# A transformer block on eight cores of a Trainium2: order of FFN one's evacuations, attention without the V product, order of FFN two's end

## The chip, the cores and the metric

The kernel runs on the eight cores of one Trainium2 chip, each with a program of its own over its share of the work. The metric is device microseconds of the slowest core, as the median over runs. Cores 0 to 3 are one die, 4 to 7 the other.

## The reference, cut to what matters

One layer over 1024 latent and 256 context tokens of width 1024, all in float32: a SwiGLU FFN, then attention (8 heads) beside gated linear attention (GLA, 4 heads), then a second SwiGLU FFN. Every part has a norm ahead, a norm behind and an adaLN modulation.

```python
def ffn_sublayer(x, g_pre, g_post, shift, scale, gate, w_in, w_out):
    h = modulate(rmsnorm(x, g_pre), shift, scale)
    a, b = jnp.split(h @ w_in, 2, axis=-1)            # w_in 1024 x 5632
    y = (jax.nn.silu(a) * b) @ w_out                  # w_out 2816 x 1024
    return x + 0.5 * gate[:, None, :] * rmsnorm(y, g_post)
...
    kv = (rmsnorm(kv_a[..., :128], p["mla_kv_norm"]) @ p["mla_w_kvb"]).reshape(b, t, 8, 64 + 64)
    k_nope, v = kv[..., :64], kv[..., 64:]
...
    s = jnp.einsum('bqhd,bkhd->bhqk', q, k) * 96 ** -0.5
    probs = jax.nn.softmax(s, axis=-1)
    mla = jnp.einsum('bhqk,bkhd->bqhd', probs, v)
```

So V is a product of the same normed vector of 128 numbers per token (here kvn) with a weight of 128 x 512, and a head's output is probs · (kvn · Wv).

## The kernel before, in words

**FFN one** is divided by hidden columns: a core holds 1280 tokens and its share of the 2816. In rounds n = 0 to 21 it makes the two halves of the hidden layer in turn (even rounds the gate's half, whose SiLU ScalarE makes, odd rounds the value's half). Rounds 2 to 21 multiply the latent 1024 x 1024 block with seven products over sums of blocks (`product`, 744), and the 256 context tokens in two plain products (`context_product`, 763). Every matrix is split into a high part `hi` and a remainder `lo`, both fp32r, and each product is three matmuls (`split3`, 59 to 63: hi·hi, lo·hi, hi·lo). The sums of blocks are made by GpSimd and VectorE, ScalarE writes `s_hi` (`s_high`, 707) and VectorE the remainder `s_lo` (`s_low`, L720), eight of them per round, into a ring of five.

TensorE's order (`first_tensor`, 779) is: products 0 to 2, context block of tile 0, products 3 to 6, context block of tile 1. Context blocks write bank 7. In an even round the first one waits until VectorE has read the odd round's bank 7:

```python
            elif n % 2:
                pe.wait_ge(silu_s, 5 * (n // 2 + 1))
            else:
                pe.wait_ge(uo_s, 5 * (n // 2))
```

`first_vector` (981) writes VectorE's order by hand. `c11`, `u2`, `u4`, `c12`, `u3`, `c22`, `c21` put the seven products together (`plus`, L983), `times` (L997) multiplies value by gate in odd rounds, `times_ctx` (L1002) does that for the context block, and `u_turn` (827, its operation is L841) makes the four differences that FFN one's second product needs; the result goes to DRAM and is split again there. Between these stand `ada_unit`s (375, L359), each a piece of the 80 of the adaLN product, which wait for a transfer of weights on SP's queue. After round 21 the second product starts with steps whose activations are `y_high` (1255, ScalarE) and `y_low` (1266, L1274 and L1277, VectorE).

**Attention and GLA** on a core's own 128 queries come from one list of steps, `STEPS` (1490), which each engine walks in order: TensorE in `second_tensor` (1796), ScalarE in `second_scalar` (2100), VectorE in `second_vector` (2407). A step claims a PSUM bank (`claim`, 1554) or four (`wide_claim`, 1583), given out in turn. `K` makes K^T of two heads at 1280 keys (L1973), `V` ten tiles of V (L1965), `s` the scores of a head (L1986), `max` and `exp` the softmax numerator, `t` turns it in ten transposes (L1994), `pv` multiplies the turned tiles with `v_f` (L2006) and VectorE scales the result into `mix` (L2632). `o` is GLA's output (L1932, L1934, L2574), `wo` splits the weights of the output projection, `mT` turns `mix` (L2012). The loads of FFN two's weights (`g1_load`, `g2_load`) stand in SP's order, `second_sync` (1711).

**FFN two** works on the core's own 128 tokens in 11 groups of 256 hidden columns. `hidden2` (2052) makes a group, ScalarE its SiLU, VectorE the product (`gated`, 2715, L2720), `turn2` (2066, L2072) transposes it in two, `u2_high` and `u2_low` split it, and `project2` (2075) adds 12 matmuls of 512 columns into banks 6 and 7. The weights' high part goes to `g2_hi`, which holds two groups: `g2_high(g)` (2344) waits until `project2(g - 2)` is done. Behind the last product ScalarE loads a table (2390), makes the sum of squares over 1024 columns (L2391) and the root, VectorE multiplies by the gain (2736) and adds the residual (2738), and SP stores 512 KB.

## Time and profile before

| | us |
|---|---|
| median of 3 runs | 1324.45 (1321.6 to 1434.49) |
| profiled execution | 1329.1 |
| its span (core 7, the slowest) | 1327.3 |
| spans of cores 0 to 7 | 1314.9, 1318.4, 1317.6, 1327.0, 1312.0, 1319.7, 1314.6, 1327.3 |
| TensorE busy (core 7) | 1255.0, 95% |
| TensorE weight loads, beside the matmuls | 1025.9, 77% |
| VectorE busy | 919.7, 69% |
| ScalarE busy | 541.1, 41% |
| GpSimd busy | 250.4, 19% |

The span is the time from the first to the last instruction of a core in the profiled execution; the execution's own time lies 1.8 us above it. TensorE's busy time counts the matmuls as the profile models them, so its 95% says that it rarely idles for long, not that nothing can be won. Stages by the profiled core: FFN one's rounds to about 655 us, its second product, the norms, the mixed projection and GLA to about 1120, attention to about 1196, output projection and FFN two to the end.

### The profile page before, as it was taken

Reading aid. Unit: us, or ns where it says so; the run is one execution under the profiler, and the core shown is the slowest. Engines: PE = TensorE matmul, PEld = TensorE weight load, DVE = VectorE, ACT = ScalarE, POOL = GpSimd, SP = SyncE. Lnnn points to the kernel's source line nnn. Section 1 sums busy time; section 2 is a strip of 40 time slices with the busy share of each in tenths; the row PEclk is TensorE's granted clock in tenths of the full one; section 3 lists DMA queues with packets and bytes.
Section 4 is the critical chain, followed back from the end, with each engine's and each line's share of the span. In section 5 each row is a group of like instructions: output and inputs, shape, how many; then the busy total and the mean of one; then the engine's idle time right before and its main releaser. Section 6 shows DMA issues by size and latency. Waiting matters only on the chain.

```text
span 1327.3 us, 17125 instructions; the slowest of 8 cores (1312.0 to 1327.3 us)
## 1 busy us (share of the span) xinstructions
PE 1255.0 (95%) x6327; PEld 1025.9 (77%) x6327; DVE 919.7 (69%) x1360; ACT 541.1 (41%) x843; POOL 250.4 (19%) x363
## 2 busy tenths in 40 slices
PE   7699899999999999999999999999989999997996
PEld 2378788888888888888788888799678887675885
DVE  2768587977887888887756566887772343456884
ACT  3364123223123222222355454464562434446773
POOL 0035334333333334343200110000002100000000
PEclk9899899999999999999999999999999999997998
DMA  8522766766766756766798775486530000347991
GB/s 267 187 80 84 233 208 197 245 198 177 250 181 211 225 188 206 226 211 206 239 291 273 235 230 172 150 259 199 175 94 18 1 17 1 126 167 278 298 343 41
DMA packets 93989, 245.04 MB, mean 185 GB/s; under 512 B 11441, under 2 KB 25169, under 8 KB 90961
## 3 DMA queue, kind: packets, MB, share of 16 engines
q1 hardware_dynamic: 86162, 220.86, 51.9%
q0 software_dynamic: 7744, 23.08, 5.8%
q8 instruction: 51, 0.84, 0.3%
q14 instruction: 32, 0.26, 0.1%
HBM read 205.87 MB, written 38.03 MB: 184 GB/s over the span
## 4 chain that ended last, share of the span: by engine, by line
PE 55%; DVE 20%; DMA 14%; issue 6%; ACT 4%; SPq 0%; DVEq 0%; ACTq 0%
PE bank L61 15%; PE bank L62 15%; PE bank L63 15%; DMA ada_w<-in_w_ada 11%; DVE ada_w L359 4%; DVE s_lo L720 3%; DVE u_f L983 3%; DVE comb L705 2%; PE bank L615 2%; PE bank L1986 1%; DMA x<-in_x_t 1%; DVE v L997 1%; DMA shift_w<-in_w_shift 1%; PE bank L465 1%; PE bank L2006 1%
## 5 line engine op out<-in xcount | busy, mean ns | idle before, releaser
L61 PE MATMUL bank<-b_hi,s_hi 128*128 128x512 f32 x624 | 249.9, 400 | 8.6 <-DVE s_lo L720 4.7
L62 PE MATMUL bank<-b_lo,s_hi 128*128 128x512 f32 x624 | 245.0, 393 | 0.0
L63 PE MATMUL bank<-b_hi,s_lo 128*128 128x512 f32 x624 | 244.3, 391 | 0.0
L61 PEld LDWEIGHTS bank<-b_hi,s_hi 128*128 128x128 f32 x624 | 118.3, 190 | 36.7 <-DVE s_lo L720 7.1
L63 PEld LDWEIGHTS bank<-b_hi,s_lo 128*128 128x128 f32 x624 | 118.2, 189 | 25.3
L62 PEld LDWEIGHTS bank<-b_lo,s_hi 128*128 128x128 f32 x624 | 118.3, 190 | 23.9 <-issue 1.7
L359 DVE CUSTOM_DVE_ANT_0 ada_w<-ada_w,cond_context 128x1024 f32<-128x1024 f32 x80 | 99.5, 1244 | 45.9 <-DMA ada_w<-in_w_ada 45.7
L61 PE MATMUL bank<-yu_hi,yw_hi 128*128 128x512 f32 x308 | 121.4, 394 | 4.3 <-DVE yu_lo L1277 4.1
L62 PE MATMUL bank<-yu_lo,yw_hi 128*128 128x512 f32 x308 | 120.4, 391 | 0.0
L63 PE MATMUL bank<-yu_hi,yw_lo 128*128 128x512 f32 x308 | 120.3, 391 | 0.0
L61 PE MATMUL bank<-bc_hi,s_hi 128*128 128x256 f32 x352 | 101.0, 287 | 11.7 <-DVE v L1002 9.0
L885 POOL DMA_DIRECT2D w2s<-in_f_out x88 | 62.2, 711 | 242.2 <-DMA w_s<-w2s 161.8
L62 PE MATMUL bank<-bc_lo,s_hi 128*128 128x256 f32 x352 | 100.3, 285 | 0.0
L63 PE MATMUL bank<-bc_hi,s_lo 128*128 128x256 f32 x352 | 100.3, 285 | 0.0
L1274 DVE TENSOR_TENSOR yw_lo<-yw_raw,yw_hi 128x512 fp32r<-128x512 f32 x77 | 55.0, 714 | 58.7 <-ACT yw_hi L1262 58.6
L715 ACT ACTIVATE s_hi<-comb 128x512 fp32r<-128x512 f32 x80 | 47.9, 623 | 104.2 <-PE bank L63 85.7
L720 DVE TENSOR_TENSOR s_lo<-comb,s_hi 128x512 fp32r<-128x512 f32 x80 | 55.6, 715 | 44.4 <-ACT s_hi L715 44.3
L922 ACT ACTIVATE v<-v 128x512 f32<-128x512 f32 x40 | 25.3, 632 | 145.3 <-DVE v L983 145.3
L61 PEld LDWEIGHTS bank<-bc_hi,s_hi 128*128 128x128 f32 x352 | 68.0, 193 | 17.2 <-DVE v L1002 12.4
L1262 ACT ACTIVATE yw_hi<-yw_raw 128x512 fp32r<-128x512 f32 x77 | 48.5, 630 | 66.5 <-DMA yw_raw<-in_f_out 35.3
L2398 DVE TENSOR_TENSOR g_lo<-g_raw,g_hi 128x2048 fp32r<-128x2048 f32 (+1 forms) x44 | 74.6, 1750 | 1.2 <-ACT g_hi L2102 1.1
L2102 ACT ACTIVATE g_hi<-g_raw 128x2048 fp32r<-128x2048 f32 x33 | 61.9, 1913 | 26.7 <-PE bank L63 26.7
(330 smaller groups left out, 2784.9 us busy)
## 6 DMA issues: line engine op xcount, KB each, us to landing
ada_w<-in_w_ada SPq DMA_DIRECT2D x80, 512.0 KB, 4.5
w_raw<-in_f_in SPq DMA_DIRECT2D x44, 512.0 KB, 6.2
g_raw<-in_f_in SPq DMA_DIRECT2D x11, 2048.0 KB, 13.6
yu_raw<-u_op SPq DMA_DIRECT2D x77, 256.0 KB, 4.0
w2s<-in_f_out POOLq DMA_DIRECT2D x88, 128.0 KB, 4.0
w_s<-w2s POOLq DMA_DIRECT2D x44, 256.0 KB, 4.2
u_op<-v SPq DMA_DIRECT2D x44, 256.0 KB, 4.9
yw_raw<-w_s SPq DMA_DIRECT2D x44, 256.0 KB, 3.1
```

The lines of the kernel that those rows point to most:

```text
L61: pe.matmul(acc, w[0], x[0], start=start, stop=False)
L62: pe.matmul(acc, w[0], x[1], start=False, stop=False)
L63: return pe.matmul(acc, w[1], x[0], start=False, stop=stop)
L359: dve.tensor_tensor_reduce(out=junk, in0=w, in1=by, scale=1.0, scalar=0.0, op0=ALU.mult, op1=ALU.add, accum_out=out).then_inc(ada_mul, 1)
L715: act.activation(s_hi[g % RING][:, :, :], s_source(n, e), ACT.Copy).then_inc(s_hi_s, 1)
L720: dve.tensor_tensor(s_lo[g % RING][:, :, :], s_source(n, e), s_hi[g % RING][:, :, :].bitcast(F32), ALU.subtract)\
L885: pool.dma_start(w2s[:, a], f1_out[2 * p + a].rearrange("p (h m) -> p h m", h=2)[:, :, x * P:(x + 1) * P])\
L983: dve.tensor_tensor(out, a, bank[:, b], ALU.add).then_inc(u_s, 1)
L1262: act.activation(yw_hi[t][:, :], yw_raw[t][:, :], ACT.Copy).then_inc(s_hi_s, 1)
L1274: dve.tensor_tensor(yw_lo[t][:, :], yw_raw[t][:, :], yw_hi[t][:, :].bitcast(F32), ALU.subtract)\
L2102: return act.activation(dst, src, ACT.Copy)
L2398: return dve.tensor_tensor(dst, src, hi.bitcast(F32), ALU.subtract)
```

## The change

Three parts. **FFN one:** in an odd round VectorE now multiplies the context block of the same round (`times_ctx(n)`) behind `c21`, ahead of the turned rows 1 to 3; before, it did so at the start of the next round, with turned rows 1 and 2 ahead of `c21`. The last adaLN unit moves from round 21 to behind the last `u_low`, and `times_ctx(21)` ahead of `y_low(2)`. **Attention:** the ten products of V and `v_f` are gone. `kvn` is turned once in ten transposes (steps `kt` 0 to 2), `pv` now gives kvn^T · probs^T (128 x 128, ten matmuls with 128 columns of moving data instead of 64), ScalarE copies it to `o_kv`, and a new step `mv` multiplies that with the head's 64 columns of Wv; VectorE scales `mv`. `o` stands ahead of `t` 0. **FFN two:** the last group's high weights get a room of their own, `g2_last`; `turn2(10)` stands behind `project2(9)`; `project2_last` makes column half 0 (bank 6) in full ahead of half 1; the last norm, the residual and the store go by halves.

```diff
@@ memory
-        v_f = put("v_f", [P, TILES, BANK], F32, at=kb(72))
+        kv_t = put("kv_t", [P, TILES, P], F32, at=kb(84))
+        o_kv = put("o_kv", [P, 2, P], F32)
+        g2_last = put("g2_last", [P, 2, D], F32R, at=kb(88))
@@ first_vector
                 def unit(i):
-                    if (n, i) in UNIT_AT:
+                    if UNIT_AT.get((n, i), LAST_UNIT) < LAST_UNIT:
                         ada_unit(dve, UNIT_AT[n, i])
-                if value:
-                    times_ctx(n - 1)
+                if n == 2:
+                    times_ctx(1)
                 s_low(dve, n, 3)
...
                     s_low(dve, n + 1, 2)
-                if not value:
-                    u_turn(dve, n, 1)
-                    u_turn(dve, n, 2)
                 c21(n)
                 if not value:
-                    u_turn(dve, n, 3)
-            y_low(dve, 2)
-            times_ctx(H - 1)
+                    times_ctx(n)
+                    for i in range(1, 4):
+                        u_turn(dve, n, i)
+            y_low(dve, 2)
             y_low(dve, 3)
             u_low(dve, H - 1)
+            ada_unit(dve, LAST_UNIT)
@@ STEPS
-            many("E", 8, 9) + [("K", 0)] + many("V", 0, 1) + [("s", 0)] + many("V", 2, 3) +
-            [("max", 0), ("exp", 0), ("S", 2)] + many("V", 4, 5) +
-            [("s", 1)] + many("V", 6, 7) + [("max", 1), ("exp", 1), ("K", 1)] + many("V", 8, 9) + [("t", 0), ("o", 0)] +
-            [x for h in range(2, HEADS) for x in [("s", h), ("max", h)] +
+            many("E", 8, 9) + [("K", 0)] + many("kt", 0, 1, 2) + [("s", 0), ("max", 0), ("exp", 0), ("S", 2)] +
+            [("s", 1), ("max", 1), ("exp", 1), ("K", 1), ("o", 0), ("t", 0)] +
+            [x for h in range(2, HEADS) for x in [("s", h), ("max", h)] + ([("mv", h - 3)] if h > 2 else []) +
...
-            [("t", HEADS - 1), ("pv", HEADS - 2), ("wo", 0), ("wo", 1), ("pv", HEADS - 1), ("g1", 0), ("mT", 0),
+            [("t", HEADS - 1), ("mv", HEADS - 3), ("pv", HEADS - 2), ("wo", 0), ("wo", 1), ("pv", HEADS - 1),
+             ("mv", HEADS - 2), ("mv", HEADS - 1), ("g1", 0), ("mT", 0),
@@ second_sync
             g1_load(2)
+            full(sp, ("mv", HEADS - 1))
             g1_load(3)
...
-            sp.wait_ge(own_sum, 4)
-            sp.dma_start(out, h_tok[:, :]).then_inc(stored, 16)
+            for c in range(2):
+                x = slice(c * BANK, (c + 1) * BANK)
+                sp.wait_ge(own_sum, 4 + c)
+                sp.dma_start(out[:, x], h_tok[:, x]).then_inc(stored, 16)
@@ second_tensor
-                pe.matmul(acc, kvn_f[:, t * P:(t + 1) * P], wkv[:, BANK:], start=True, stop=True)\
-                    .then_inc(b_full(("V", t)), 1)
+                for j, t in enumerate(range(4 * i, min(4 * i + 4, TILES))):
+                    last = pe.transpose(acc[:, j * P:(j + 1) * P], kvn_f[:, t * P:(t + 1) * P], ident)
+                last.then_inc(b_full(("kt", i)), 1)
...
-                    last = pe.matmul(acc[:, 0:VD], p_t[h % 2][:, t * P:(t + 1) * P], v_f[:, t, x], start=t == 0,
+                    last = pe.matmul(acc[:, 0:P], kv_t[:, t], p_t[h % 2][:, t * P:(t + 1) * P], start=t == 0,
...
+            def mv(h):
+                acc = claim(pe, ("mv", h))
+                freed(pe, ("pv", h))
+                pe.matmul(acc[:, 0:VD], o_kv[:, h % 2], wkv[:, BANK + h * VD:BANK + (h + 1) * VD], start=True, stop=True)\
+                    .then_inc(b_full(("mv", h)), 1)
...
+            def project2_last():
+                g = GROUPS - 1
+                pe.wait_ge(u2_lo_s, g + 1)
+                pe.wait_ge(g2_lo_s, 2 * g + 2)
+                for c, done in ((0, y2_half), (1, y2_mm)):
+                    x = slice(c * BANK, (c + 1) * BANK)
+                    for i in range(2):
+                        last = split3(pe, bank[:, 6 + c], (u2_hi[:, g % 2, i], u2_lo[:, g % 2, i]),
+                                      (g2_last[:, i, x], g2_lo[g % G_SLOTS][:, i, x]), False, i == 1)
+                    last.then_inc(done, 1)
...
+            project2(GROUPS - 2)
             turn2(GROUPS - 1)
-            project2(GROUPS - 2)
-            project2(GROUPS - 1)
+            project2_last()
@@ second_scalar (kt 0 and 2 here, kt 1 on VectorE)
+            def pv(h):
+                src = full(act, ("pv", h))
+                if h >= 2:
+                    full(act, ("mv", h - 2))
+                copy(o_kv[:, h % 2], src[:, 0:P]).then_inc(b_free(("pv", h)), 1)
...
-                if g >= 2:
+                if g == GROUPS - 1:
+                    act.wait_ge(h2_mm, G_SLOTS * 2)
+                elif g >= 2:
                     act.wait_ge(y2_mm, g - 1)
...
-            act.activation(sq_junk[:, :], y, ACT.Square, accum_out=stat("y2")).then_inc(own_sq, 1)
-            act.wait_ge(own_sq, 2)
-            root("y2", D).then_inc(own_root, 1)
+            act.preload_act_table_set(EXP_LN)
+            first, both = stat("y2"), stat("y2", 1)
+            act.wait_ge(y2_half, 1)
+            act.activation(sq_junk[:, 0:BANK], bank[:, 6], ACT.Square, accum_out=first).then_inc(own_sq, 1)
+            act.wait_ge(own_sq, 2)
+            link(act, "act", act.activation(first, first, ACT.Identity, bias=eps[:, :], scale=1.0 / D))
+            act.wait_ge(y2_mm, GROUPS)
+            act.activation(sq_junk[:, BANK:], bank[:, 7], ACT.Square, accum_out=both).then_inc(own_sq, 1)
+            act.wait_ge(own_sq, 3)
+            link(act, "act", act.activation(both, both, ACT.Ln, bias=first, scale=1.0 / D))
+            act.activation(both, both, ACT.Exp, scale=-0.5).then_inc(own_root, 1)
@@ second_vector: tmp, then h_tok, each in two halves behind own_sq c + 2 and own_root 3
```

VectorE, end of an odd round in the middle of FFN one, before: L841 is a turned row, L983 `c21`, L997 its product with the gate, L1002 the context block, L720 a remainder of the next round.

```order
L841 TENSOR_TENSOR v<-v 128x512
L841 TENSOR_TENSOR gt_f<-v,u_f 128x512
L983 TENSOR_TENSOR u_f<-u_f,bank 128x512
L997 TENSOR_TENSOR v<-v,u_f 128x512
L841 TENSOR_TENSOR u_f<-v,gt_f 128x512
L1002 TENSOR_TENSOR v<-v,bank 128x2x256
L720 TENSOR_TENSOR s_lo_102<-comb,s_hi_97 128x512
L720 TENSOR_TENSOR s_lo_103<-comb,s_hi_98 128x512
```

And after (the same lines are L844, L986, L1000, L1005 and L723):

```order
L986 TENSOR_TENSOR u_f<-u_f,bank 128x512
L1000 TENSOR_TENSOR v<-v,u_f 128x512
L1005 TENSOR_TENSOR v<-v,bank 128x2x256
L844 TENSOR_TENSOR v<-v 128x512
L844 TENSOR_TENSOR gt_f<-v,u_f 128x512
L844 TENSOR_TENSOR u_f<-v,gt_f 128x512
L723 TENSOR_TENSOR s_lo_102<-comb,s_hi_97 128x512
L723 TENSOR_TENSOR s_lo_103<-comb,s_hi_98 128x512
```

The context block moved ahead of all three turned rows, and the next round's first remainder still stands directly behind the same six operations.

TensorE, attention from the first K to behind the third, before: `wkv,kvn_f` is V (L1965), `kvn_f,wkv` K, `k_f,q_f` scores, `kv_ring,kd` GLA's state.

```order
L1973 MATMUL bank<-kvn_f,wkv 128x512 x2
L1973 MATMUL bank<-kvn_f,wkv 128x256
L1965 MATMUL bank<-wkv,kvn_f 128x512 x2
L1986 MATMUL bank<-k_f,q_f 128x512 x2
L1986 MATMUL bank<-k_f,q_f 128x256
L1965 MATMUL bank<-wkv,kvn_f 128x512 x2
L1919 MATMUL bank<-kv_ring,kd 128x128 x8
L1965 MATMUL bank<-wkv,kvn_f 128x512 x2
L1986 MATMUL bank<-k_f,q_f 128x512 x2
L1986 MATMUL bank<-k_f,q_f 128x256
L1965 MATMUL bank<-wkv,kvn_f 128x512 x2
```

And after: L1970 is the transposes of `kvn`, L1937 the first matmul of `o`.

```order
L1978 MATMUL bank<-kvn_f,wkv 128x512 x2
L1978 MATMUL bank<-kvn_f,wkv 128x256
L1970 MATMUL bank<-const_sb,kvn_f 128x128 x10
L1991 MATMUL bank<-k_f,q_f 128x512 x2
L1991 MATMUL bank<-k_f,q_f 128x256
L1924 MATMUL bank<-kv_ring,kd 128x128 x8
L1991 MATMUL bank<-k_f,q_f 128x512 x2
L1991 MATMUL bank<-k_f,q_f 128x256
L1978 MATMUL bank<-kvn_f,wkv 128x512 x2
L1978 MATMUL bank<-kvn_f,wkv 128x256
L1937 MATMUL bank<-kv_own,attn 128x128
```

All ten tiles of V went out, ten transposes stand behind the first K, and `o` follows the second K.

TensorE, end of FFN two, before: the transposes of the last group (L2072) stand ahead of the products with group 9's weights (`g_lo_311`); `g_lo_312` is group 10.

```order
L61 MATMUL bank<-g_hi,u_hi 128x512
L62 MATMUL bank<-g_lo_310,u_hi 128x512
L63 MATMUL bank<-g_hi,u_lo 128x512
L2072 MATMUL bank<-const_sb,u_317 128x128 x2
L61 MATMUL bank<-g_hi,u_hi 128x512
L62 MATMUL bank<-g_lo_311,u_hi 128x512
L63 MATMUL bank<-g_hi,u_lo 128x512
```

And after (here `g_lo_312` is group 9, `g_lo_313` and `g_last` group 10, L2082 the transposes):

```order
L61 MATMUL bank<-g_hi,u_hi 128x512
L62 MATMUL bank<-g_lo_312,u_hi 128x512
L63 MATMUL bank<-g_hi,u_lo 128x512
L2082 MATMUL bank<-const_sb,u_319 128x128 x2
L61 MATMUL bank<-g_last,u_hi 128x512
L62 MATMUL bank<-g_lo_313,u_hi 128x512
L63 MATMUL bank<-g_last,u_lo 128x512
```

The transposes moved behind the twelve matmuls of group 9, directly ahead of group 10's.

## Rows read from the trace of the kernel before

**Rows 1.** Cores: span and mean granted clock of two cores.
```profile
core 3: 1327.0 us, clock 0.979
...
core 7: 1327.3 us, clock 0.980
```

**Rows 2.** Who waited for whom, TensorE: core 7, then core 3; us, times, longest.
```profile
PE bank L61 <- DVE v L1002: 9.0, 8, 1.5
...
PE bank L61 <- DVE v L1002: 6.0, 6, 1.3
```

**Rows 3.** Timeline, DVE, one odd round of FFN one: start, us, [idle before].
```profile
395.63 0.69 DVE L841 TENSOR_TENSOR v<-v 128x512 f32<-128x512 f32 x1
...
398.78 0.83 DVE L841 TENSOR_TENSOR u_f<-v,gt_f 128x512 f32<-128x512 f32 x1
...
399.53 0.67 DVE L1002 TENSOR_TENSOR v<-v,bank 128x512 f32<-128x512 f32 x1
...
404.98 0.69 DVE L720 TENSOR_TENSOR s_lo<-comb,s_hi 128x512 fp32r<-128x512 f32 x1 [1.22 <-ACT s_hi L715]
```

**Rows 4.** Timeline, PE, first context matmul of the next round.
```profile
400.26 0.39 PE L61 MATMUL bank<-bc_hi,s_hi 128*128 128x256 f32 x1 [1.06 <-DVE v L1002]
```

**Rows 5.** Timeline, DVE, ACT, DVE and then PE, end of FFN one.
```profile
638.65 1.23 DVE L359 CUSTOM_DVE_ANT_0 ada_w<-ada_w,cond_context 128x1024 f32<-128x1024 f32 x1 [2.31 <-DMA ada_w<-in_w_ada]
...
643.25 0.63 ACT L1264 ACTIVATE yu_hi<-yu_raw 128x512 fp32r<-128x512 f32 x1 [0.24 <-DMA yu_raw<-u_op]
...
645.28 0.68 DVE L1277 TENSOR_TENSOR yu_lo<-yu_raw,yu_hi 128x512 fp32r<-128x512 f32 x1
...
653.18 0.77 PE L61 MATMUL bank<-yu_hi,yw_hi 128*128 128x512 f32 x1 [2.16 <-DVE yu_lo L1277]
```

**Rows 6.** Windows: us, PE, PEld, DVE, ACT, POOL, then granted clock (PEclk).
```profile
653.00:655.00 2.00, 1.82 (x4) 1.50 (x5) 2.00 (x4) 1.31 (x2) 1.59 (x3) 0.51 0.99 356
...
1152.00:1154.00 2.00, 2.00 (x4) 0.78 (x3) 0.00 (x0) 0.00 (x0) 0.00 (x0) 0.50 0.78 313
```

**Rows 7.** Chain of waits, TensorE in q, V, turn, PV: start, us.
```profile
1114.03 3.57 PE bank L1958 x32
...
1123.20 1.72 PE bank L1965 x4
...
1163.17 1.09 PE bank L1994 x10
...
1164.26 2.18 PE bank L2006 x20
```

**Rows 8.** Groups by shape, ScalarE, attention: copy of K; reads of 128x128.
```profile
L2102 ACT ACTIVATE k_f<-bank 64x1280 f32<-64x1280 f32 x4 | 4.9, 1228 | 11.1 <-PE bank L1973 11.1
...
L2274 ACT ACTIVATE kd<-bank 128x128 f32<-128x128 f32 x4 | 1.1, 278 | 1.5 <-PE bank L1934 1.4
```

**Rows 9.** Timeline, PE, DVE, PE, around the third head's scores.
```profile
1142.24 0.49 PE L1932 MATMUL bank<-kv_own,attn 128*128 128x128 f32 x2 [0.28 <-ACT v_f L2102]
...
1146.55 1.13 DVE L2574 SCALAR_TENSOR_TENSOR mix<-bank,stats,own 128x128 f32<-128x128 f32 x4 [3.87 <-ACT stats L2278]
...
1150.82 4.11 PE L1986 MATMUL bank<-k_f,q_f 96*128 96x512 f32 x6 [1.10 <-ACT probs L2261]
```

**Rows 10.** Timeline, end of FFN two: PE, then ACT, then DVE.
```profile
1311.57 0.51 PE L2072 MATMUL bank<-const_sb,u 128*128 128x128 f32 x2 [2.84 <-DVE u L2720]
...
1315.84 0.39 PE L62 MATMUL bank<-g_lo,u_hi 128*128 128x512 f32 x1
...
1318.79 0.39 PE L63 MATMUL bank<-g_hi,u_lo 128*128 128x512 f32 x1
...
1319.21 1.28 ACT L2390 ACT_TABLE_LOAD   x1 [6.71 <-PE bank L63]
...
1321.65 1.22 DVE L2736 TENSOR_TENSOR tmp<-bank,row_last 128x1024 f32<-128x1024 f32 x1 [7.20 <-ACT sq_junk L2391]
...
1322.91 1.28 DVE L2738 SCALAR_TENSOR_TENSOR h_tok<-tmp,stats,h_tok 128x1024 f32<-128x1024 f32 x1
```

More of the change, by code:

```diff
@@ L1999, in pv @@
                 wide_freed(pe, ("t", h))
-                freed(pe, ("V", TILES - 1))
-                freed(pe, ("V", TILES - 2))
-                x = slice(h * VD, (h + 1) * VD)
+                for i in range(3):
+                    freed(pe, ("kt", i))
                 for t in range(TILES):
@@ L2016, in mT @@
                 acc = flat(wide_claim(pe, ("mT", 0)))
-                for name in (("pv", HEADS - 1), ("pv", HEADS - 2), ("o", 0)):
+                for name in (("mv", HEADS - 1), ("mv", HEADS - 2), ("o", 0)):
                     freed(pe, name)
@@ L2243, in rot, with kt @@
                     copy(k_f[NOPE:QK, slot], side[NOPE:QK, :]).then_inc(rotated_s, 1)
-            def V(t):
-                if t % 2 == 0:
-                    src = full(act, ("V", t))
-                    copy(v_f[:, t], src).then_inc(b_free(("V", t)), 1)
+            def kt(i):
+                if i != 1:
+                    src = full(act, ("kt", i))
+                    w = min(4, TILES - 4 * i)
+                    copy(flat(kv_t[:, 4 * i:4 * i + w]), src[:, 0:w * P]).then_inc(b_free(("kt", i)), 1)
+            def pv(h):
[3 more added lines that the diff above has]
+                copy(o_kv[:, h % 2], src[:, 0:P]).then_inc(b_free(("pv", h)), 1)
             def K(pr):
@@ L2347, in g2_high @@
                     act.wait_ge(wo_mm, DK)
[L2348 removed]
+                if g == GROUPS - 1:
+                    act.wait_ge(h2_mm, G_SLOTS * 2)
+                elif g >= 2:
                     act.wait_ge(y2_mm, g - 1)
[L2350 removed]
+                copy(g2_split(g), g2_raw[g % G_SLOTS][:, :, :]).then_inc(g2_hi_s, 1)
             y = flat(bank[:, 0:2])
@@ L2603, in q, with kt @@
                 dve.tensor_tensor(q_f[r], q_f[r], src[r], ALU.add).then_inc(w_free(("q", 0)), 1)
-            def V(t):
-                if t % 2:
-                    src = full(dve, ("V", t))
-                    dve.tensor_copy(v_f[:, t], src).then_inc(b_free(("V", t)), 1)
+            def kt(i):
+                if i == 1:
+                    src = full(dve, ("kt", i))
+                    dve.tensor_copy(flat(kv_t[:, 4:8]), src).then_inc(b_free(("kt", i)), 1)
             def K(pr):
@@ L2625, in t_, with mv @@
                 dve.tensor_copy(p_t[h % 2][:, 0:BANK], src).then_inc(w_free(("t", h)), 1)
-            def pv(h):
-                src = full(dve, ("pv", h))
+            def mv(h):
+                src = full(dve, ("mv", h))
                 wide_freed(dve, ("s", h))
@@ L2734, in second_vector @@
             u2_low(GROUPS - 1)
-            dve.wait_ge(own_sq, 2)
-            link(dve, "dve", dve.tensor_tensor(tmp[:, :], flat(bank[:, 6:8]), row_last[:, :], ALU.mult))
+            for c in range(2):
+                x = slice(c * BANK, (c + 1) * BANK)
+                dve.wait_ge(own_sq, c + 2)
+                link(dve, "dve", dve.tensor_tensor(tmp[:, x], bank[:, 6 + c], row_last[:, x], ALU.mult))
             dve.wait_ge(own_root, 3)
-            dve.scalar_tensor_tensor(out=h_tok[:, :], in0=tmp[:, :], scalar=stat("y2"), in1=h_tok[:, :], op0=ALU.mult,
-                                     op1=ALU.add).then_inc(own_sum, 1)
+            for c in range(2):
+                x = slice(c * BANK, (c + 1) * BANK)
+                dve.scalar_tensor_tensor(out=h_tok[:, x], in0=tmp[:, x], scalar=stat("y2", 1), in1=h_tok[:, x],
+                                         op0=ALU.mult, op1=ALU.add).then_inc(own_sum, 1)
         def second_pool(pool):
```

35 lines of the change are left out of this document (17 added, 18 removed).

## Prediction

> **What bounds the kernel now.** I read the table of cores first. Core 7 and core 3 end together, at 1327.3 and 1327.0 us [rows 1], and the next core is 7 us earlier. So the metric goes by two cores, one on each die, and a gain counts only as far as both have it. The page gives TensorE 95% busy, VectorE 69%: TensorE is the bound nearly everywhere, and what can be won is its gaps, its own work, and the stretches at a low clock.
>
> The waits of TensorE name the first gap. In even rounds of FFN one the first context matmul waits for VectorE's `times_ctx` (L1002): 9.0 us in 8 waits on core 7, 6.0 us in 6 on core 3 [rows 2]. The timeline shows one: `times_ctx` runs from 399.53 to 400.20 behind turned rows [rows 3], and TensorE, ready at 399.20, starts at 400.26 [rows 4].
>
> The second place is the start of FFN one's second product: TensorE idles 2.16 us for `yu_lo` [rows 5], and the window behind it shows the granted clock at 0.51 [rows 6], the lower of its two levels. The third is attention: ten V products at 0.86 us each (1.72 for two [rows 7]), and, in front of the third head's scores, an idle 1.10 after which these take 4.11 us at the lower level [rows 9, 6]. The fourth is the end: TensorE idles 2.84 us before the last turn, and from its last matmul (1318.79 + 0.39 = 1319.18) to the end of the last VectorE operation (1322.91 + 1.28 = 1324.19) lie 5.0 us in which it does nothing [rows 10].
>
> **FFN one.** `times_ctx` of an odd round now has three turned rows fewer ahead of it. From row to row they take about 0.75 us (the one at 398.78 ends where L1002 starts, 0.75 later [rows 3]), so it ends 2.2 us earlier, at 398.0 in that round, and TensorE asks at 399.20. The longest wait is 1.5 us [rows 2], so 2.2 covers each: all of them go, 9.0 us on core 7 and 6.0 on core 3. Is something late next? The next round's first remainder has the same work ahead of it as before. TensorE needs it after 24 matmuls of 256 columns. Thirteen of 512 columns lie between 1315.84 and 1318.79 [rows 10], 0.227 each, so 24 half as long take 2.7 us. From 399.20 that makes 401.9, and the first remainder is written by about 400.8. The 1.1 us of slack suffice. VectorE's next idle, 1.22 us for ScalarE's `s_hi` [rows 3], hangs on ring slots that TensorE frees; with TensorE 1.06 us earlier, it shrinks to about 0.2, and VectorE is not the one that is late. Term: −6.0 on core 3 (bounds 0 and −6.0; a loss is rival D), −9.0 on core 7.
>
> The last adaLN unit leaves round 21. Its DMA wait of 2.31 us and, up to 641.19, its 2.5 us of work stood ahead of that round's end [rows 5]. Not all 4.8 come back, because the second step's `yu_lo`, which ended at 645.96, needs ScalarE's `yu_hi`, ready at 643.88 [rows 5]: it can end at 643.95 + 0.68 = 644.6, 1.35 earlier. `times_ctx(21)` now goes ahead of the third step's remainder, +0.67. So TensorE starts that step 0.7 us earlier, after an idle of about 1.5 instead of 2.16. Whether the clock still falls is open: at half clock some eight matmuls cost 0.43 instead of 0.227, about 1.6 us. Waits of 1.5 [rows 2] are in FFN one's streams too, and there the clock is 0.98 over the whole core [rows 1]. I take half of it: −1.5 (bounds −0.7 and −2.3). The unit itself now stands ahead of the fifth step's remainder, on a VectorE with idle time there, which I price at nothing; without that cover it costs up to its 2.5 us, once.
>
> **Attention.** Ten V products go: 10 × 0.86 = −8.6. Ten transposes come at 0.109 [rows 7]: +1.1. The third, `kt` 2, takes the bank of the first, and so waits until ScalarE has copied K (1.23) and `kt` 0. A 128x128 read takes 0.28 and K's 1280 columns 1.23 [rows 8], so 512 columns about 0.55. That is 1.8 us beside the 0.9 of the first eight transposes: a new gap of about 1.1 with the handoffs. Behind the second K, `o` now stands ahead of `t` 0. VectorE's four `mix` operations of `o` (1.1 us [rows 9]) come before its share of turning, and the second head's turn waits about 1.3. Old gaps of 0.28 and 1.10 [rows 9] go, since they waited for evacuations of V and for this turn's neighbours. Gaps: +1.1 + 1.3 − 1.4 = +1.0.
>
> `pv` streams 128 columns instead of 64. Per pass of TensorE the trace shows 0.109 us for 64 (2.18 in 20) and 0.112 for 128 (3.57 in 32, the q product) [rows 7], since another weight tile is loaded each time: 160 passes × 0.003 = +0.5. Five `mv` inside the loop, two passes each: 5 × 0.22 = +1.1. At the end `mix` is complete later by the `o_kv` copy (0.28), the last `mv` (0.22) and VectorE's `wo` remainder in front of the scaling (some 0.4): +0.9. Sum: −8.6 + 1.1 + 1.0 + 0.5 + 1.1 + 0.9 = −4.0.
>
> The Trainium skill speaks against this at `pv`: "TensorE: Matmul & The Clock Gate", section "Back-to-back issue gap", gives about 60 cycles for up to 64 columns and 134 for 128. By that rule an estimate from the page for 160 passes would be 74 cycles more each, 4.9 us at 2.4 GHz. The rows above, in which both sizes take nearly the same, disagree with it, so it stands in no term.
>
> The scores' 4.11 us at a granted 0.50 would be about 2.05 at the upper level [rows 6, 9]. The new gaps, 1.1 and 1.3, are as long as the one before it, so I leave one such stretch in. Bounds: −2.0 (a second one comes) and −6.0 (none is left).
>
> **FFN two.** The group before the last fills the idle: 12 matmuls, 2.7 us, where TensorE idled 2.84. The last turn then finds its input ready. A new gap opens between it and the last products: ScalarE's and VectorE's split of two 128 columns. From TensorE's idle start 1308.73 (1311.57 − 2.84): 2.7 + 0.45 (turn) + 1.05 (gap: two operations of about 0.4 and the handoffs) + 2.7 = 1315.65, and with the last matmul's tail 1315.9. Before it was 1319.18: −3.3. Half of that is the clock: 24 matmuls and a turn would be 5.9 us at full rate and took 7.6. If the new gap lowers it, −1.7.
>
> Behind the last matmul: the table load of 1.28 [rows 10] is out of the way. Squares over 512 columns instead of 1024 (which took until 1321.65, 1.16 after the load), half of the gain product (0.6 of 1.22) and the two halves of the last sum (1.28) remain: 0.6 + 0.6 + 1.28 and 0.75 for handoffs and the root = 3.2 instead of 5.0: −1.8. Half a store at the end instead of a whole one is put at −0.3; no row shows the half. Term: −5.4 (bounds −3.5 and −6.0).
>
> **Sum.** Core 3: −6.0 − 1.5 − 4.0 − 5.4 = −16.9, a span of 1310.1. Core 7: −19.9, 1307.4. So core 3 is then the slowest, and the gain is 16.9. The profiled execution, 1329.1, is 4.7 above the median of the runs, which I take as its offset: 1324.45 − 16.9 = 1307.5.
>
> **Rivals.**
> A, the forecast: 1307.5.
>
> B, the gaps move instead of going. For it: TensorE's stalls for VectorE's remainders are many in FFN one, and VectorE's operations are no fewer; low stretches follow short idles [rows 6, 9]. Against: the slack worked out above. Price: 3.6 of the 6.0 come back, the end runs at the low clock (+1.6), the second product's start too (+0.8), a second low stretch comes in attention (+2.0): 1307.5 + 8.0 = 1315.5.
>
> C, `pv` is paid by moving columns: 64 more in each of 160 passes at 0.109 = +17.4, so 1324.9, no change. Against: q's 128 columns at 0.112 [rows 7]. By the page of the Trainium skill named above, "TensorE: Matmul & The Clock Gate", the price would be its estimate of 4.9, and the time 1312.4.
>
> D, slower. The three turned rows now stand between `times_ctx` and the next round's first remainder. If VectorE reaches them later than it does now, product 3 waits for them: 2.2 us in each of ten pairs of rounds, +22 in place of −6.0: 1307.5 + 6.0 + 22 = 1335.5. It decides once VectorE runs over 1.1 us later against TensorE than in rows 3 and 4. Against: the same operations stood ahead of that remainder before.
>
> E, more than forecast: no low clock is left in attention (−6.0) nor at the two other places (−2.3, −6.0), and core 3 gains 9.0 as core 7 does: −23.3, so 1301. For it: core 7's waits show there is as much to win.
>
> **How the numbers follow.** A 0.60, B 0.22, C 0.05, D 0.03, E 0.10. The range goes from 1298 (E, with 3 us for its unknown handoffs) to 1316 (B); outside it lie C, D and the edges of B and E, under two in ten. A measurement of this kernel tells about 2% from no change, 26.5 us. Faster by over that means below 1298.0: only E with more on top, 0.08. Slower by over it means above 1350.9: D with more on top, 0.01. Between them 0.91.
>
> **What would show it.** TensorE's wait for the context block should be gone on all cores, with no equally large one for `s_lo` in its place; that confirms the first step and falsifies B there. A wait on `s_lo` of about 2 us per pair is D. `pv` at 2.2 us per ten matmuls confirms its price; 4.4 is C. The window at the third head's scores and the one behind `yu_lo` show the clock. The last turn should start without idle, with about 1 us behind it, and the end should follow the last matmul by 3.2 us. The forecast is wrong if the two slowest cores gain less than 11 us or more than 23.

## The result: 1307.7 us, 1.2% faster, and the profile after

The changed kernel takes 1307.72 us as the median of its runs, against 1324.33 of the kernel before: a ratio of 0.9876, 95% interval 0.9858 to 0.9894. That is 16.6 us less. One run of each kernel (1332.2 and 1434.5 us) fell in the slower state of the chip, and the ratio leaves these out. The profiled execution, 1308.8 us, has a span of 1307.1 us on core 7; core 3, level with it before [rows 1], now ends 9 us earlier.

Table of cores after:

```profile
core 3: 1298.0 us, clock 0.982
...
core 7: 1307.1 us, clock 0.984
```

Who waited for whom, TensorE of core 7, after (us in total, times, longest). Behind it stands the wait for `s_lo` before, on core 7, and then the same wait on core 3, before and after:

```profile
PE bank L61 <- DVE s_lo L723: 9.2, 9, 3.5
...
PE bank L61 <- DVE yu_lo L1279: 4.5, 3, 2.5
...
PE bank L1999 <- DVE p_t L2662: 1.1, 1, 1.1
...
PE bank L61 <- DVE u_lo L2435: 0.9, 1, 0.9
PE bank L1970 <- ACT kv_t L2125: 0.9, 1, 0.9
```

```profile
PE bank L61 <- DVE s_lo L720: 4.7, 3, 4.1
```

```profile
PE bank L61 <- DVE s_lo L720: 8.3, 4, 5.9
...
PE bank L61 <- DVE s_lo L723: 5.1, 2, 4.9
```

No line for `times_ctx` (now L1005) is left on any core: the 9.0 us of [rows 2] are gone. But on core 7 the waits for `s_lo` grew from 4.7 us in 3 to 9.2 in 9, half of what went. On core 3 they fell, from 8.3 to 5.1. On the mean of eight cores, the waits for `times_ctx` are 2.5 us over the five kernels profiled here that still have them (3.5 in the kernel before itself), and those for `s_lo` 5.6; in the nine kernels without them `s_lo` has 6.4. So about a third comes back, and core 7 alone misleads. The longest idle for `yu_lo`, 2.16 in [rows 5], is 2.52 on core 7 now.

Timeline of TensorE, attention, after (`kt` 2, the turn of head 1, `pv` of head 0, and the scores of head 3, heads counted from 0; these scores are the ones that the prediction calls the third head's):

```profile
1118.60 0.44 PE L1970 MATMUL bank<-const_sb,kvn_f 128*128 128x128 f32 x2 [0.93 <-ACT kv_t L2125]
...
1133.36 1.31 PE L1999 MATMUL bank<-const_sb,probs 128*128 128x128 f32 x10 [1.06 <-DVE p_t L2662]
1134.51 2.40 PE L2010 MATMUL bank<-p_t,kv_t 128*128 128x128 f32 x20
1136.74 2.31 PE L1991 MATMUL bank<-k_f,q_f 96*128 96x512 f32 x6
```

Windows after, the first around the end of the new idle of 1.06, the second around the end of the idle of 2.52, 8 us into FFN one's second product, whose line follows (granted clock behind POOL):

```profile
1133.00:1135.00 2.00, 1.64 (x15) 1.64 (x16) 1.97 (x4) 0.02 (x1) 0.00 (x0) 1.00 0.41 63
...
646.00:648.00 2.00, 1.39 (x4) 1.18 (x5) 2.00 (x3) 0.00 (x0) 1.84 (x3) 0.74 0.76 155
```

```profile
646.61 0.47 PE L61 MATMUL bank<-yu_hi,yw_hi 128*128 128x512 f32 x1 [2.52 <-DVE yu_lo L1279]
```

Head 3's scores, 4.11 us long in [rows 9], take 2.15 (2.31 with the last matmul's tail), and the window behind the idle of 1.06 shows the clock at 1.00. Behind the idle of 2.52 core 7 still falls to the lower level, and the window that holds both levels has 0.74.

`pv` and the scores behind it, where nothing waits between them, before and after:

```profile
1164.10 2.34 PE L2006 MATMUL bank<-v_f,p_t 128*128 128x64 f32 x20
1166.44 2.42 PE L1986 MATMUL bank<-k_f,q_f 96*128 96x512 f32 x6
```

```profile
1148.62 2.40 PE L2010 MATMUL bank<-p_t,kv_t 128*128 128x128 f32 x20
1150.86 2.35 PE L1991 MATMUL bank<-k_f,q_f 96*128 96x512 f32 x6
```

From start to start, 20 passes take 2.24 us with 128 columns and 2.34 with 64. The 2.18 of [rows 7] is of the chain of waits, which counts from the end of the step before; `pv` after takes 2.23 there. By either reading the 64 additional columns cost at most 0.05 us in ten pairs of passes.

End of FFN two after, timeline of TensorE, then ScalarE, VectorE and the store:

```profile
1297.19 0.38 PE L2082 MATMUL bank<-const_sb,u 128*128 128x128 f32 x2
1298.50 0.50 PE L61 MATMUL bank<-g_last,u_hi 128*128 128x512 f32 x1 [0.93 <-DVE u_lo L2435]
...
1301.13 0.39 PE L63 MATMUL bank<-g_last,u_lo 128*128 128x512 f32 x1
```

```profile
1298.01 1.28 ACT L2420 ACT_TABLE_LOAD   x1
1300.20 0.60 ACT L2423 ACTIVATE sq_junk<-bank 128x512 f32<-128x512 f32 x1 [0.91 <-PE bank L63]
...
1301.62 0.60 ACT L2427 ACTIVATE sq_junk<-bank 128x512 f32<-128x512 f32 x1 [0.40 <-PE bank L63]
```

```profile
1302.41 0.69 DVE L2775 TENSOR_TENSOR tmp<-bank,row_last 128x512 f32<-128x512 f32 x1 [0.80 <-ACT sq_junk L2427]
1303.13 1.41 DVE L2779 SCALAR_TENSOR_TENSOR h_tok<-tmp,stats,h_tok 128x512 f32<-128x512 f32 x2
```

```profile
1303.91 1.01 SPq L1797 DMA_DIRECT2D out<-h_tok  x2
```

The turn has no idle ahead of it, 0.93 behind it, and the last products run at the upper level (1298.84 to 1301.13 are ten steps, 0.229 each). From the last matmul's end, 1301.52, to the end of `h_tok`, 1304.54, lie 3.0 us instead of 5.0 [rows 10], and 2.6 to the end of the span instead of 3.1.

**The stages.** Four marks divide each core's trace: the first matmul of FFN one's second product (at 645.0 us on core 7 before, not at about 655), the first of K, the first of the turn of `mix`, and the end. Means over the eight cores of one profiled execution each, in us:

| kernel | start to second product | to K | K to turn of mix | to the end |
|---|---|---|---|---|
| before | 638.0 | 475.9 | 71.6 (71.2 to 72.9) | 133.4 |
| changed | 635.3 | 473.2 | 64.6 (64.6 to 64.7) | 128.2 |
| changed, again | 630.9 | 471.7 | 64.6 | 128.1 |
| FFN one alone | 631.2 | 471.8 | 72.0 (71.2 to 74.6) | 133.8 |
| attention alone | 633.5 | 476.1 | 64.6 | 133.6 |
| FFN two alone | 633.2 | 475.5 | 71.6 (71.2 to 72.9) | 127.8 |

The last two columns repeat within a few tenths as long as the clock stays up, the first does not: it is 633 to 638 for the three kernels with the old code there and 631 to 635 for the three with the new. What scatters in it was not traced. So the experiments are judged by stages, and FFN one's rounds by a mark of their own: from the first context block of round 5 to the second product the quickest cores take 414.1 us, and what a core has above that is its excess.

### The profile page after: what moved, and what is told of

Same layout as the page of the kernel before. It is cut to its first block, busy times and chain, and to the rows that moved or that the text cites. A ratio compares the mean times of both kernels' runs of the same rounds, so it can differ in the third digit from the quotient of the medians.

```text
span 1307.1 us, 17153 instructions; the slowest of 8 cores (1297.5 to 1307.1 us)
## 1 busy us (share of the span) xinstructions
PE 1243.1 (95%) x6333; PEld 1023.2 (78%) x6333; DVE 917.0 (70%) x1358; ACT 540.6 (41%) x851; POOL 255.2 (20%) x363
## 4 chain that ended last, share of the span: by engine, by line
PE 68%; DVE 12%; DMA 12%; issue 4%; ACT 4%; SPq 0%; DVEq 0%; ACTq 0%
PE bank L61 20%; PE bank L62 19%; PE bank L63 19%; DMA ada_w<-in_w_ada 8%; DVE ada_w L362 2%; PE bank L618 2%; DVE s_lo L723 1%; DMA x<-in_x_t 1%; PE bank L1991 1%; DVE u_f L986 1%; PE bank L2010 1%; PE bank L468 1%; DMA shift_w<-in_w_shift 1%; PE bank L1893 1%; PE bank L1999 1%
## 5 line engine op out<-in xcount | busy, mean ns | idle before, releaser
L723 DVE TENSOR_TENSOR s_lo<-comb,s_hi 128x512 fp32r<-128x512 f32 x80 | 56.7, 730 | 42.1 <-ACT s_hi L718 42.0
L61 PEld LDWEIGHTS bank<-yu_hi,yw_hi 128*128 128x128 f32 x308 | 58.2, 189 | 18.0 <-DVE yw_lo L1276 5.7
## 6 DMA issues: line engine op xcount, KB each, us to landing
g_raw<-in_f_in SPq DMA_DIRECT2D x11, 2048.0 KB, 13.6
```

What stands on the lines that cost most here:

```text
L61: pe.matmul(acc, w[0], x[0], start=start, stop=False)
L723: dve.tensor_tensor(s_lo[g % RING][:, :, :], s_source(n, e), s_hi[g % RING][:, :, :].bitcast(F32), ALU.subtract)\
```

## Experiments

**The three parts, each alone on the kernel before.** The edit is the diff shown ahead, one part of it at a time.

```diff
@@ FFN one alone
+                    times_ctx(n)
+                    for i in range(1, 4):
+                        u_turn(dve, n, i)
...
+            ada_unit(dve, LAST_UNIT)
```

> The kernel before with the FFN one part alone. Theory (each part's gain is its own): FFN one's wait on times_ctx gone on every core, about half of it back as waits on s_lo, so the first stage 3 to 6 us shorter on the slow cores, the start of the second product 1 to 3 us shorter; in all 1324.3 - 6 = 1318 (1315 to 1321). Attention 71.2 us from the first K to the turn of mix, and the end as before. Rival (FFN one's gaps only move, and the gain is elsewhere): within 1.5 us of before.

Measured: 1318.5 us, ratio 0.9974 (0.9948 to 0.9999). The second stage is 471.8 instead of 475.9, 4.1 less. The mean excess in the rounds is 1.2 us, against 4.7 in the kernel before, each in one execution.

```diff
@@ attention alone
-                    last = pe.matmul(acc[:, 0:VD], p_t[h % 2][:, t * P:(t + 1) * P], v_f[:, t, x], start=t == 0,
+                    last = pe.matmul(acc[:, 0:P], kv_t[:, t], p_t[h % 2][:, t * P:(t + 1) * P], start=t == 0,
```

> The kernel before with the attention part alone. Theory: from the first K to the turn of mix 64.6 us on every core instead of 71.2 (72.9 where the clock fell): -6.6, or -8.3 on a core with the clock low before; in all 1324.3 - 7.5 = 1317 (1315 to 1319), FFN one's waits on times_ctx (1 to 9 us by core) unchanged. Rival (the 8.3 us of core 7 are partly the clock that another part gave back): some core still shows 66 us or more there.

Measured: 1316.4 us, 0.9949 (0.9930 to 0.9969), and 64.6 us on all eight cores: −6.6, or −8.3 where the clock had been low. `times_ctx` is waited for up to 5.9 us on a core, so that wait is still there. The part's gain is its own.

```diff
@@ FFN two alone
+                if g == GROUPS - 1:
+                    act.wait_ge(h2_mm, G_SLOTS * 2)
...
+            project2(GROUPS - 2)
             turn2(GROUPS - 1)
+            project2_last()
```

> The kernel before with the FFN two part alone. Theory: from the first matmul of FFN two to the end 102.2 to 102.6 us on every core instead of 107.1, -4.7 in all: 1319.6 (1318 to 1321). Idle ahead of the last turn 0 instead of 2.84, 0.9 behind it, and 5.6 us from the last matmul to the end instead of 8.1. Rival (the store by halves or the clock gives part of it back): -3 or less.

Measured: 1318.2 us, 0.9957 (0.9938 to 0.9975). From the turn of `mix` to the end 127.8 instead of 133.4: −5.6 by these marks. The whole execution is the slowest core's, and its FFN one scatters by several us; the three gains, 0.26%, 0.51% and 0.43%, sum to 1.20%, and the change has 1.24%.

**The place of `times_ctx`.** It stays in its own round but goes behind the turned rows:

```diff
                 if not value:
-                    times_ctx(n)
                     for i in range(1, 4):
                         u_turn(dve, n, i)
+                    times_ctx(n)
```

> The changed kernel with times_ctx(n) behind the three turned rows instead of ahead of them. Theory (the place ahead of the turned rows removes the wait): times_ctx ends 2.2 us later, TensorE waits for it again for 1 to 9 us by core, about half of that in place of waits on s_lo: 1307.7 + 3 = 1311 (1309 to 1314). Rival (c21 ahead of the turned rows does it, or VectorE's lag only moves between waits): 1307.7 within 1 us, waits on s_lo down by as much as those on times_ctx come back.

Measured: 1308.3 us, 0.9870 (0.9845 to 0.9896). TensorE waits for it again, here on core 5 (waits of TensorE):

```profile
PE bank L61 <- DVE s_lo L723: 6.0, 3, 4.6
...
PE bank L61 <- DVE v L1005: 5.3, 4, 1.7
```

The time does not tell the two orders apart; it is the rival's number and not the 1311 of the theory. The excess tells a little. Over all executions profiled here, it is 1.8 us as the mean of nine kernels with `times_ctx` ahead of the turned rows (1.0 to 3.1 by kernel), and 3.5 of five with it behind them (2.8 to 4.7). So this edit is worth about 1.8 us on a mean core, with an uncertainty of about half of that, since the two groups overlap by kernel. The waits for `times_ctx` that it removes are 2.5 on the mean of the five. Of the rest of FFN one's part nothing is lost here: the second stage is 471.5.

**The adaLN unit back in round 21:**

```diff
-                    if UNIT_AT.get((n, i), LAST_UNIT) < LAST_UNIT:
+                    if (n, i) in UNIT_AT:
...
-            ada_unit(dve, LAST_UNIT)
```

> The changed kernel with the last adaLN unit back in round 21. Theory (the unit's DMA wait and its 2.5 us hold back the first steps of FFN one's second product): TensorE's waits for gt_f and yu_lo come back from 3.4 to 4 to 6 us per core and the clock of the first 20 us falls to 0.91 on half of the cores or more; from the second product's start to the first K 475.5 us instead of 472 to 473. Rival (the moved times_ctx and the turned rows do it): 473 or less, and no fall of the clock.

Measured: 1310.3 us, 0.9921 (0.9892 to 0.9949). The second stage is 476.0 on the mean core, 475.2 at least: all of the gain is gone. Core 0: its wait for `yu_lo` and a window 10 us into the second product, with the unit back, and then the same wait in the changed kernel:

```profile
PE bank L61 <- DVE yu_lo L1278: 4.4, 3, 2.4
```

```profile
638.50:640.50 2.00, 2.00 (x7) 1.52 (x6) 2.00 (x3) 0.00 (x0) 1.76 (x4) 0.50 0.89 232
```

```profile
PE bank L61 <- DVE yu_lo L1279: 3.2, 5, 1.4
```

The mean clock of the first 20 us of that product is 0.91 on 6 of 8 cores before, and 1.00 on 7 of 8 after; only core 7, whose wait stayed at 2.5, has 0.91 there. With the unit back it is 0.91 on 6 of 8 again. So the unit's place decides both the wait and, on most cores, the clock.

**FFN two without the new room:**

```diff
...
-            return g2_last[:, :, :] if g == GROUPS - 1 else g2_hi[:, g % 2]
+            return g2_hi[:, g % 2]
...
-                if g == GROUPS - 1:
-                    act.wait_ge(h2_mm, G_SLOTS * 2)
-                elif g >= 2:
+                if g >= 2:
```

> The changed kernel without the room g2_last: the last group's high part goes to g2_hi and waits for project2(8) again; the order of TensorE is the changed one. Theory A (as the prediction had it: the group before the last fills the idle): the last turn still starts without idle, 0.9 behind it, 0 to 0.5 us more ahead of the last products; FFN two to the end 102.3 to 102.8. Theory B (the room removes the wait: ScalarE's copy of the last high weights, 1.9 us, stood ahead of the last SiLU and waited for project2(8)): the turn's input comes as late as before, covered only by project2(9), and the remainder of the weights, VectorE's 2.35 us behind it, becomes late: 1 to 2 us of new idle ahead of the last products, 103.2 to 104.5.

Measured: 1308.3 us, 0.9894 (0.9873 to 0.9916), and from the turn of `mix` to the end 133.2 us, as in the kernel before. All of the part's 5 us are gone, with the halves and the early table load still there, and more than either theory gave. The ratio of the whole time, 0.9894 against the changed kernel's 0.9876, shows little of that, as the two intervals overlap. Core 7, timelines of TensorE and ScalarE, and a window:

```profile
1276.65 0.38 PE L2082 MATMUL bank<-const_sb,u 128*128 128x128 f32 x2
...
1282.96 0.67 PE L61 MATMUL bank<-g_hi,u_hi 128*128 128x512 f32 x1 [3.18 <-DVE u_lo L2433]
...
1287.40 0.38 PE L2082 MATMUL bank<-const_sb,u 128*128 128x128 f32 x2
```

```profile
1279.88 1.91 ACT L2125 ACTIVATE g_hi<-g_raw 128x2048 fp32r<-128x2048 f32 x1 [5.95 <-PE bank L63]
1281.69 0.36 ACT L2401 ACTIVATE gate<-bank 128x256 f32<-128x256 f32 x1
```

```profile
1284.00:1286.00 2.00, 2.00 (x7) 1.52 (x6) 1.17 (x2) 0.00 (x0) 0.00 (x0) 0.50 0.00 0
```

ScalarE copies the last group's high part at 1279.88, when project2(8) is done, then makes the last SiLU (1281.69), then the split of group 9. So `project2(9)` is now what waits, 3.18 us, and most of it runs at 0.50. Theory B had this at 1 to 2 us of idle. The kernel before shows the same chain on ScalarE (timeline of core 7):

```profile
1308.82 1.91 ACT L2102 ACTIVATE g_hi<-g_raw 128x2048 fp32r<-128x2048 f32 x1 [5.95 <-PE bank L63]
1310.64 0.37 ACT L2371 ACTIVATE gate<-bank 128x256 f32<-128x256 f32 x1
1310.90 0.38 ACT L2102 ACTIVATE u_hi<-bank 128x256 fp32r<-128x256 f32 x1
```

**The room alone, on the kernel before:**

```diff
...
-                if g >= 2:
+                if g == GROUPS - 1:
+                    act.wait_ge(h2_mm, G_SLOTS * 2)
+                elif g >= 2:
                     act.wait_ge(y2_mm, g - 1)
-                copy(g2_hi[:, g % 2], g2_raw[g % G_SLOTS][:, :, :]).then_inc(g2_hi_s, 1)
+                copy(g2_split(g), g2_raw[g % G_SLOTS][:, :, :]).then_inc(g2_hi_s, 1)
```

> The kernel before with nothing of the change but the room g2_last for the last group's high weights; TensorE's order, the squares, sums and store stay as before. Theory B (the room removes the wait): the last turn starts without the idle of 2.84 though project2(9) still stands behind it, and the low clock behind the idle goes: from the turn of mix to the end 133.3 - 4.4 = 129 us on every core, and no gap between the turn and the last products. Theory A (the order fills the idle): 2 to 3 us of idle stay ahead of the turn, 132 us or more.

Measured: 129.4 us from the turn of `mix` to the end, −4.0, and no wait of TensorE ahead of the turn or behind it, on any core (1320.5 us in all, ratio 0.9973, 0.9916 to 1.0030, so the whole time does not show a gain). Core 7, ScalarE and then the last turn on TensorE:

```profile
1285.78 1.92 ACT L2106 ACTIVATE g_last<-g_raw 128x2048 fp32r<-128x2048 f32 x1
1288.82 0.39 ACT L2377 ACTIVATE gate<-bank 128x256 f32<-128x256 f32 x1 [1.11 <-PE bank L63]
```

```profile
1291.60 0.38 PE L2076 MATMUL bank<-const_sb,u 128*128 128x128 f32 x2
```

The copy is out of the way before the last group's gate is ready, and the turn starts without idle, though TensorE's order is that of the kernel before. The room is the cause of the first 4 us. What the part has beyond them, 1.2 us in the changed kernel and 1.6 in FFN two alone, are the halves and the early table load, less what the new order costs.

**The turn early, with the room:**

```diff
-            project2(GROUPS - 2)
             turn2(GROUPS - 1)
+            project2(GROUPS - 2)
             project2_last()
```

> The changed kernel with turn2(10) ahead of project2(9) again, as in the kernel before, and with the room g2_last. Theory A (the order fills the idle): an idle of 2 to 3 us returns ahead of the turn, FFN two to the end 104 us or more. Theory B (the room alone brings the turn's input early): no idle ahead of the turn, and none behind it either, since its split lies beside project2(9): the 0.93 us behind the turn and the slow first matmul go, 102.3 - 1.1 = 101.2 us.

Measured: 126.8 us from the turn of `mix` to the end, 1.4 less than the changed kernel (1305.2 us, 0.9876, 0.9842 to 0.9910). No wait stands ahead of the turn, and the 0.93 behind it is gone. The new order of TensorE, then, costs 1.4 us; the gain comes from the room, the halves and the early table load.

**Attention's two gaps.**

```diff
-            many("E", 8, 9) + [("K", 0)] + many("kt", 0, 1, 2) + [("s", 0), ("max", 0), ("exp", 0), ("S", 2)] +
-            [("s", 1), ("max", 1), ("exp", 1), ("K", 1), ("o", 0), ("t", 0)] +
+            many("E", 8, 9) + [("K", 0)] + many("kt", 0, 1) + [("s", 0)] + many("kt", 2) + [("max", 0), ("exp", 0), ("S", 2)] +
+            [("s", 1), ("max", 1), ("exp", 1), ("K", 1), ("t", 0), ("o", 0)] +
```

> The changed kernel with kt 2 behind the first head's scores and t 0 ahead of o. Theory (the two gaps come from the order of evacuations): the gap of 0.93 ahead of kt 2 goes, with a wait of up to 0.5 for K's copy ahead of the scores instead; the gap of 1.06 ahead of the second turn shrinks to 0.3 or less; from the first K to the turn of mix 64.6 - 1.3 = 63.3 us on every core. Rival (other evacuations come last there, as the 0.28 and 1.10 in the kernel before with t 0 ahead of o): 64.3 or more, and a low clock on one or two cores (66 us).

Measured: 65.6 us on all cores, 1.0 more, so the theory falls (1305.6 us in all, 0.9883, 0.9864 to 0.9902). Core 7, timeline of TensorE:

```profile
1104.57 2.39 PE L1991 MATMUL bank<-k_f,q_f 96*128 96x512 f32 x6 [0.54 <-ACT k_f L2125]
...
1114.39 1.31 PE L1999 MATMUL bank<-const_sb,probs 128*128 128x128 f32 x10 [1.13 <-ACT probs L2291]
...
1124.02 2.20 PE L1991 MATMUL bank<-k_f,q_f 96*128 96x512 f32 x5 [1.05 <-ACT probs L2291]
```

The gap ahead of `kt` 2 became 0.54 ahead of the scores, as expected. The gap ahead of the turn of head 1 went too. But the turn of head 0 now waits 1.13 and head 3's scores 1.05 for the softmax: `o` had covered the one, and the gap that went had stood in for the other.

**All three places at once,** with `t` 0 ahead of `o` on ScalarE and VectorE alone, and in FFN one `y_low(2)` ahead of round 21's three last turned rows:

```diff
+        EVACS = STEPS[:at_o] + [("t", 0), ("o", 0)] + STEPS[at_o + 2:]
...
-            for kind, i in STEPS:
+            for kind, i in EVACS:
```

> The changed kernel with three places reordered. (1) turn2(10) ahead of project2(9). (2) kt 2 behind the first head's scores, and on ScalarE and VectorE, not on TensorE, t 0 ahead of o. (3) y_low(2) ahead of the three last turned rows of round 21. Theory: (1) 126.7 us from the turn of mix to the end instead of 128.2; (2) the gap of 1.06 ahead of the second turn goes, since VectorE's share of t 0 no longer stands behind mix, and that of 0.93 becomes 0.54: 64.6 - 1.4 = 63.2; (3) TensorE's yu_lo waits 2 to 3 us instead of 2 to 4.6 and from the second product's start to the first K 471.5 instead of 472.9; in all about 4 us less than the changed kernel: 1304 (1301 to 1306). Rival: (2) gives nothing, as in the kernel with t 0 ahead of o on every engine (65.6), since the next wait is for the softmax's exp; then 1305 to 1307.

Measured: 1306.0 us, 0.9853 (0.9796 to 0.9910). FFN two 127.0 as expected; the second stage 473.7, so the third edit gives nothing; attention 66.0 (65.0 to 68.4), 1.4 more: 0.4 on the cores with a full clock, the rest from three cores on which it fell behind an idle of 1.75. Core 7, TensorE and VectorE:

```profile
1128.24 1.98 PE L1995 MATMUL bank<-k_f,q_f 96*128 96x512 f32 x4 [1.75 <-ACT probs L2295]
```

```profile
1123.98 1.12 DVE L2615 SCALAR_TENSOR_TENSOR mix<-bank,stats,own 128x128 f32<-128x128 f32 x4 [2.23 <-ACT stats L2312]
1125.02 1.48 DVE L2659 TENSOR_REDUCE stats<-bank 128x1 f32<-128x1280 f32 x1
```

VectorE's `mix` waits for ScalarE, which now comes to `o` later, and the maximum of head 2 stands behind `mix`; head 3's scores wait for head 2's exp. In this place the chain of mix, maximum and exp sets the pace, and the gap of 1.06 in the changed kernel lies beside it.

**The changed kernel again, and the two edits that held.** The first has no edit; the second:

```diff
+            many("E", 8, 9) + [("K", 0)] + many("kt", 0, 1) + [("s", 0)] + many("kt", 2) + [("max", 0), ("exp", 0), ("S", 2)] +
...
             turn2(GROUPS - 1)
+            project2(GROUPS - 2)
             project2_last()
```

> The changed kernel, unaltered, on the same chip as the next one. Theory: as in its first profile 64.6 us from the first K to the turn of mix, 128.2 from there to the end, 1307.7 (1305 to 1310). It also shows how much of FFN one's waits is of the single execution: between 0 and 6 us per core over 17 rounds without a wait.

> The changed kernel with turn2(10) ahead of project2(9) and kt 2 behind the first head's scores; o and t 0 stay as they are, since both other orders cost 1.0 and 1.4 us. Theory: from the first K to the turn of mix 64.6 - 0.4 = 64.2 (the gap ahead of kt 2 becomes 0.5 ahead of the scores), from there to the end 126.8, so 1.8 less than the changed kernel beside it: 1306 (1304 to 1308), a difference too small for the interval to show, read from the stages. Rival: the softmax's exp comes last and the 0.4 do not appear (64.6).

Measured: 1306.1 us, 0.9846 (0.9820 to 0.9872), for the changed kernel, and 1304.3, 0.9838 (0.9815 to 0.9860), for the other. By stages the second has 64.2 instead of 64.6 and 126.7 instead of 128.1, on every core, so 1.8 us; the intervals of the whole time do not resolve that. It is the best version found, and no more than that can be said.

## Why the prediction came out, point by point

The time was forecast as 1307.5 and is 1307.7. The steps did not fit as well, and that the sum did is luck. Forecast for core 3 were −6.0, −1.5, −4.0 and −5.4; measured on a mean core are about −1.8 (by the excess), −3.5, −6.6 and −5.2. Three misses, +4.2, −2.0 and −2.6, cancelled. By core the forecast does not hold either: core 3 was to be the slowest and to gain 16.9, but it gained 29.0, past the 23 that the prediction named as a sign of being wrong, and core 7, which gained 20.2 where 19.9 was forecast, is the slowest. The profiled execution gained 20.3 us and the median 16.6, since it stood 4.7 above the median before and stands 1.1 above it now; the prediction took that offset as constant.

**FFN one, `times_ctx`: direction right, size too large.** The wait went on every core, as forecast. The step that failed is "all of them go, 9.0 us on core 7 and 6.0 on core 3" taken as time: on core 7 the `s_lo` waits grew by 4.5, and across kernels 2.5 us of waits on the mean core gave about 1.8 us. A likely reason, which no run tests by itself: VectorE's work per round is the same, and a wait of TensorE lets it catch up; with the wait gone, another remainder is late. Rival B was right here in part. Core 7's first stage fell by 6.5 us, core 3's by 13.6, but one execution each cannot part that from scatter: core 3's excess in the rounds is 9.8 before and 0 after, and core 1's 3.9 and 5.1.

**Start of the second product: −1.5 forecast, −3.5 measured** (475.7 as the mean of five kernels with the unit in round 21, 472.3 of nine with it moved). The part on the wait was too small: it was worked out from one core's rows, and on four other cores waits for `gt_f`, 1.3 to 2.2 us before, went as well. And the clock, of whose price the term took half, came back on most cores. On core 7 itself the term was 0 in the profiled execution (475.9 and 476.0): its idle stayed, and so did the low clock. Why it stayed there is open.

**Attention: −4.0 forecast, −6.6 measured, −8.3 on cores 3 and 7.** The new gaps came out near their prices (0.93 and 1.06 against 1.1 and 1.3). Term by term, from start to start on core 0, with the forecast in brackets: V −9.0 (−8.6), transposes +1.3 (+1.1), waits in the loop 2.5 before and 2.8 after, so +0.3 (+1.0), `pv` in the loop −0.4 (+0.5), `mv` in the loop +1.0 (+1.1), the end from the last two `pv` on +0.6 (+0.9), and all other steps together −0.3, for which there was no term. So the step that was most mis-sized is the price of `pv`, taken from two rows of 0.109 and 0.112 a pass, and next the balance of waits: others than the two named went or shrank too (0.24 for a bank ahead of V, and the last one ahead of the turn of `mix`, 1.92 before and 1.55 after). On cores 3 and 7 another 1.7 is the stretch of low clock that the sum kept and that came on no core in this stage. The table of the Trainium skill ("TensorE: Matmul & The Clock Gate", "Back-to-back issue gap"), which the page gives for the gap of matmuls taken alone and not for a stream in which each has its weight load, would have made `pv` dearer by an estimated 4.9 in all. Here each pass has another weight tile, and the trace does not show that cost: 64 and 128 columns both take 0.11 to 0.12 us a pass.

**FFN two: −5.4 forecast, −5.2 measured, for a wrong reason.** "The group before the last fills the idle" is the step that failed. The idle of 2.84 came from ScalarE, which made the last SiLU behind a copy that waited for project2(8). `g2_last` takes that wait away; the room alone gives 4.0, the order and the halves without the room 0.2, the room with the old order and the halves 6.6. So the predicted time of the part was hit by an order that costs 1.4 and a room that the forecast did not price. The idle ended at VectorE's `u`, so I read the order of TensorE and not what stood ahead of the SiLU on ScalarE. The price of the end behind the last matmul, 3.2 forecast and 3.0 measured, held.

**The rivals.** C is excluded by `pv`'s 2.24 us. D did not come: all waits for `s_lo` on core 7 sum to 9.2 us, not to 2 per pair of rounds. E was right about attention's clock. FFN one lies between A and B: the waits for `times_ctx` are gone, and part of them came back.

## What to carry to other kernels

When an engine's idle ends at a value, follow that value back through every engine's queue until something waits for the idle engine itself: here it was a copy in the way of a SiLU, waiting for a buffer. In this kernel, moving work around the idle moved it, and a second buffer removed it. Where two engines run close to each other in a long loop, count only part of a removed wait as gain (here 1.8 of 2.5 us on the mean core, and half on the core that was looked at first). Read such a wait on all cores and in more than one execution. And test the parts of a change in stages that repeat within tenths, when the whole scatters by several us.
